# Sums of decayed keys off the matrix engine, the suffix sum carried in its bank, and separate even and odd instruction lists

**Trace summary.** The page is one execution under the profiler, slowest core; times in us unless marked ns, Lnnn a source line. Parts: engine busy times, 40 slices in busy tenths (PEclk is TensorE's granted clock), DMA queues, the critical chain, the costliest instruction groups (busy, mean ns, idle before and its releaser), DMA issues.

```text
span 623.8 us, 10522 instructions; the slowest of 8 cores (614.1 to 623.8 us)
## 1 busy us (share of the span) xinstructions
PE 559.0 (90%) x3390; PEld 494.8 (79%) x3390; DVE 437.6 (70%) x581; ACT 327.9 (53%) x494; POOL 242.3 (39%) x167
## 2 busy tenths in 40 slices
PE   3689789999999999976877998998999997999993
PEld 0346668888878887755867998998999997999993
DVE  0566768788786878777899586566455689749762
ACT  2326746666666666554494741436566644433432
POOL 1005315554646556464580632286000346715000
PEclk9787978888888889989977998999999999999997
DMA  7994243424332433360423313352433565797501
GB/s 232 331 356 145 76 167 102 126 76 136 111 122 101 136 103 105 102 206 1 142 78 139 99 69 136 136 176 95 136 136 136 203 205 185 217 299 250 197 1 69
DMA packets 19686, 91.04 MB, mean 146 GB/s; under 512 B 3232, under 2 KB 3232, under 8 KB 12848
## 3 DMA queue, kind: packets, MB, share of 16 engines
q1 hardware_dynamic: 18768, 85.12, 40.8%
q0 software_dynamic: 576, 4.19, 2.1%
q10 hardware_dynamic: 288, 1.05, 0.6%
HBM read 89.30 MB, written 1.05 MB: 145 GB/s over the span
## 4 chain that ended last, share of the span: by engine, by line
PE 72%; DVE 11%; issue 5%; ACT 5%; DMA 5%; SPq 1%; DVEq 0%; ACTq 0%
PE ps L729 12%; PE ps L730 11%; PE ps L731 11%; PE ps L614 4%; PE ps L615 4%; PE ps L616 4%; PE ps L668 4%; DMA ada_w<-ada 4%; PE ps L669 4%; PE ps L670 4%; DVE w_lo L1353 3%; PE ps L604 2%; PE ps L583 1%; DVE m_sum L1498 1%; PE ps L829 1%
## 5 line engine op out<-in xcount | busy, mean ns | idle before, releaser
L1353 DVE TENSOR_TENSOR w_lo<-stage,w_hi 128x1024 fp32r<-128x1024 f32 x82 | 127.4, 1581 | 49.4 <-ACT w_hi L996 49.3
L996 ACT ACTIVATE w_hi<-stage 128x1024 fp32r<-128x1024 f32 x82 | 85.3, 1057 | 100.4 <-PE ps L731 90.7
L729 PE MATMUL ps<-h_own_hi,w_hi 128*128 128x256 f32 (+1 forms) x384 | 111.6, 291 | 8.0 <-DVE w_lo L1353 5.2
L1717 POOL TENSOR_TENSOR m_sum<-m_sum,m_part 128x512 f32<-128x512 f32 x63 | 84.2, 1345 | 75.0 <-ACT m_part L1005 74.6
L730 PE MATMUL ps<-h_own_lo,w_hi 128*128 128x256 f32 (+1 forms) x384 | 110.6, 288 | 0.0
L731 PE MATMUL ps<-h_own_hi,w_lo 128*128 128x256 f32 (+1 forms) x384 | 110.2, 287 | 0.0
L729 PEld LDWEIGHTS ps<-h_own_hi,w_hi 128*128 128x128 f32 x384 | 74.6, 194 | 9.0 <-issue 8.9
L731 PEld LDWEIGHTS ps<-h_own_hi,w_lo 128*128 128x128 f32 x384 | 74.6, 194 | 0.0
L730 PEld LDWEIGHTS ps<-h_own_lo,w_hi 128*128 128x128 f32 x384 | 74.2, 193 | 0.1
L1005 ACT ACTIVATE m_part<-ps,scale_bwd 128x512 f32<-128x512 f32 x56 | 38.1, 685 | 39.0 <-DVE m_sum L1366 35.5
L668 PE MATMUL ps<-kw_hi,xn_hi 128*128 128x512 f32 x112 | 48.9, 436 | 5.8 <-ACT m_part L1005 4.9
(11 more groups left out here) (261 smaller groups left out, 1444.3 us busy)
## 6 DMA issues: line engine op xcount, KB each, us to landing
stage<-chunks SPq DMA_DIRECT2D x41, 1024.0 KB, 5.5
xs<-xr SPq DMA_DIRECT2D x17, 512.0 KB, 5.9
ada_w<-ada SPq DMA_DIRECT2D x8, 1024.0 KB, 15.2
xt<-xt SPq DMA_DIRECT2D x16, 512.0 KB, 7.0
xr_s<-xr SPq DMA_DIRECT2D x13, 512.0 KB, 3.3
gate_w<-ada POOLq DMA_DIRECT2D x4, 1024.0 KB, 7.6
gk_in<-gk SPq DMA_DIRECT2D x9, 256.0 KB, 6.7
wk_in<-wk SPq DMA_DIRECT2D x4, 512.0 KB, 20.8
```

The costliest lines, as they stand in the source:

```text
L729: pe.matmul(bank, lhs[0], rhs[0], start=first, stop=False)
L996: act.activation(w_hi[n % 2][:, :, cols], stage[n % STAGES][:, :, cols], ACT.Copy).then_inc(chunk_hi, 1)
L1353: dve.tensor_tensor(w_lo[n % 2][:, :, cols], stage[n % STAGES][:, :, cols], w_hi[n % 2][:, :, cols].bitcast(F32), ALU.subtract).then_inc(c ...
L1717: pool.tensor_tensor(m_sum[1][:, c, :], m_sum[1][:, c, :], m_part[n % 2][:, :], ALU.add).then_inc(m_bwd_added, 1)
```

**Timings so far.**

| | before |
|---|---|
| median of 3 runs | 621.77 us (617.73 to 631.03) |
| the profiled execution: time, span | 625.38 us, 623.8 us |
| spans of the 8 cores | 614.5, 614.7, 615.0, 615.2, 614.1, 615.9, 621.8, 623.8 us |
| granted clock of the 8 cores | 0.962, 0.957, 0.955, 0.956, 0.958, 0.955, 0.917, 0.909 |
| busy on the slowest core | PE 559.0 (90%), DVE 437.6 (70%), ACT 327.9 (53%), POOL 242.3 (39%) |
| chain that ended last | PE 72%, DVE 11%, issue 5%, ACT 5%, DMA 5% |

**Reference program.**

```python
h = rms_norm(x, g_pre) * (1.0 + scale) + shift
k = h @ w_k                                   # 512 columns, 4 heads of 128
la = log_sigmoid(lr @ gk_up + gk_bias) / 16   # decay logs, same shape as k
# state that enters a core's tokens, forward (backward is its mirror):
#   sum over earlier tokens j of  exp(sum of la behind j) * k_j  (outer) v_j
# with v_j = h_j @ w_v, and h_j = xn_j * h_scale + h_shift
```

**Change tried.** The suffix sum's bank is no longer begun anew for each pair with the sum of all logs nearer. It stays, scaled by 1 or 0 in place between pairs. The plain sum of the decayed keys is added on VectorE and GpSimd (from two buffers `dec`), and summed over partitions with two matmuls once, in the next stage. Products by row tiles are then 8 in a pair, not 9. The lists of ScalarE and VectorE in the far tiles are written apart for even and odd `it`, and TensorE's suffix stands ahead of the logits in even rounds.

```diff
 def m_before(it):   # b = (it - 3) // 2
-    ... range(CS * b + 2, CS * b + 4) if it % 2 else range(CS * b + 7, CS * b + CS)
+    ... range(KT * b + 2, KT * b + 4) if it % 2 else range(KT * b + 6, KT * b + KT)
 def m_behind(it):   # b = (it - 2) // 2
-    ... range(CS * b + 4, CS * b + 7) if it % 2 else range(CS * b, CS * b + 2)
+    ... range(KT * b + 4, KT * b + 6) if it % 2 else range(KT * b, KT * b + 2)
# TensorE
 def suffix(t):
-    pe.wait_ge(acc_ready, b + 1)
-    if s: farther_r x la_hi[0], farther_r x la_lo[0]
-    else: ones_r x acc_hi, ones_r x acc_lo          (start=True)
-    nearer_r x la_hi[s], nearer_r x la_lo[s]
+    if s:   wait dec_ready t;                rest = farther_r
+    elif t: wait sum_kept b, farther_ready b; rest = farther_kept
+    if t:   rest x la_hi[1 - s], rest x la_lo[1 - s]
+    nearer_r x la_hi[s] (start=(t == 0)), nearer_r x la_lo[s]
 def far_product(n):
-        if c == 0:
-            pe.matmul(bank, ones_r[:, :], hi, start=(e == 0), stop=False)
-            last = pe.matmul(bank, ones_r[:, :], lo, start=False, stop=(e == 1))
 # rounds
+    if it % 2 == 0 and 2 <= it < FAR: suffix(it - 1)
     gate_logits(it)
-    if 1 <= it < FAR: suffix(it - 1)
+    if it % 2 and it < FAR: suffix(it - 1)
     keys(it); low_rank(it + 1)
-    m_behind products; spread_rstd(it + 2)
+    odd: one m_behind product; spread_rstd(it + 2); the other.  even: as before
 # next stage, behind the first key chunk
+    pe.wait_ge(kd_fwd_added, SLOTS)
+    pe.matmul(ps[:, KD_BANK[0]], ones[:, :], m_sum[0][:, 0, :], start=True, stop=True)
+    pe.wait_ge(kd_bwd_step, 2 * SLOTS)
+    pe.matmul(ps[:, KD_BANK[1]], ones[:, :], m_sum[1][:, 0, :], start=True, stop=True)
# ScalarE
 def decay(t):
-    act.wait_ge(kw_ready, t)
-    act.activation(dec[:, :], ps[:, S_BANK], ACT.Exp, scale=1.0 / NORMALIZER)
+    act.wait_ge(kw_ready, t - 1); act.wait_ge(kd_paired, b)
+    act.activation(dec[s][:, :], ps[:, S_BANK], ACT.Exp, scale=1.0 / NORMALIZER)
+    if s and b + 1 < SLOTS:
+        act.activation(ps[:, S_BANK], ps[:, S_BANK], ACT.Copy, scale=vecs[:, V_KEEP + b + 1:...])
+even it: split_xn(it-1), product, decay(it-1), log_abs, log_exp, split_kw(it-1), log_ln,
+         sum_squares, log_hi, 3 products, low_rank_hi(it+1), split_h(it+2)
+odd it:  decay(it-1), log_abs, log_exp, split_kw(it-1), log_ln, split_xn(it-1), split_gk,
+         sum_squares, log_hi, product, low_rank_hi(it+1), 2 products, split_h(it+2), product
-         acc_hi <- acc (once in a pair)
# VectorE
+even it: product, split_h(it+1), product, add_bias, decay_keys(it-1), inverse_rms, split_rows(it-1),
+         diagonal, split_kw(it-1), log_decay, log_lo, 2 products, norm_xt(it+2), low_rank_lo(it+1)
+odd it:  product, add_bias, product, decay_keys(it-1), add_kd_fwd, split_h(it+1), diagonal, log_decay,
+         split_kw(it-1), split_gk, split_rows(it-1), log_lo, product, norm_xt(it+2), low_rank_lo(it+1), product
+add_kd_fwd: m_sum[0][:, 0, :] += kd_pair * fwd share
# GpSimd, in a pair
-    acc_lo = acc - acc_hi; acc += la (twice); acc *= keep
+    kd_pair = dec[0] + dec[1]; kd_bwd = kd_pair * bwd share; m_sum[1][:, 0, :] += kd_bwd
+    farther_kept = farther_r * keep                 (128 x 128)
```

More of the change, by code:

```diff
@@ L211, in build_program @@
     la_lo = [a for a, _ in la_lo_place]
[L212 to L215, removed]
+    kd_pair = buf("kd_pair", [P, DK], START, TAIL)
+    dec_place = [place(f"dec{s}", [P, DK], START, TAIL) for s in range(2)]
+    dec = [a for a, _ in dec_place]
+    kd_bwd = buf("kd_bwd", [P, DK], START, TAIL)
+    farther_kept = buf("farther_kept", [P, P], START, TAIL, F32R)
     KW = 4
@@ L330, in build_program @@
     la_ready, la_hi_ready, la_lo_ready = sem("la_ready"), sem("la_hi_ready"), sem("la_lo_ready")
-    acc_hi_ready, acc_ready, acc_summed = sem("acc_hi_ready"), sem("acc_ready"), sem("acc_summed")
+    sum_kept, farther_ready = sem("sum_kept"), sem("farther_ready")
+    kd_paired, kd_fwd_added, kd_bwd_step, kd_summed = (sem(n) for n in (
+        "kd_paired", "kd_fwd_added", "kd_bwd_step", "kd_summed"))
     suffix_done, dec_ready, kd_ready, kw_hi_ready, kw_ready = (sem(n) for n in (
@@ L703, in _ @@
                     far_product(n)
+                if it % 2 == 0 and 2 <= it < FAR:
+                    suffix(it - 1)
                 if it < FAR:
@@ L707, in _ @@
                     key_shift(range(4, KT))
-                if 1 <= it < FAR:
+                if it % 2 and it < FAR:
                     suffix(it - 1)
@@ L713, in _ @@
                     low_rank(it + 1)
[L714 to L717, removed]
+                behind = list(m_behind(it))
+                if it % 2:
+                    for n in behind[:1]:
+                        far_product(n)
+                    if it + 2 < FAR + 1:
+                        spread_rstd(it + 2)
+                    for n in behind[1:]:
+                        far_product(n)
+                else:
+                    for n in behind:
+                        far_product(n)
+                    if it + 2 < FAR + 1:
+                        spread_rstd(it + 2)
             own_low_rank()
@@ L773, in _ @@
                 if d == 0:
-                    pe.wait_ge(m_part_ready, CS * SLOTS)
+                    pe.wait_ge(m_part_ready, KT * SLOTS)
+                    pe.wait_ge(kd_fwd_added, SLOTS)
+                    pe.matmul(ps[:, KD_BANK[0]], ones[:, :], m_sum[0][:, 0, :], start=True, stop=True).then_inc(kd_summed, 1)
+                    pe.wait_ge(kd_bwd_step, 2 * SLOTS)
+                    pe.matmul(ps[:, KD_BANK[1]], ones[:, :], m_sum[1][:, 0, :], start=True, stop=True).then_inc(kd_summed, 1)
                     pe.wait_ge(lr_own_ready, 1)
@@ L1002, in bwd_share @@
                     act.wait_ge(m_bwd_added, n - 1)
[L1003 to L1007, removed]
-                before = list(m_before(it))
[L1009 to L1013, removed]
+                b, c = n // KT, n % KT
@@ new lines, in bwd_share, with low_rank_hi, log_abs @@
+                act.activation(m_part[n % 2][:, :], ps[:, m_bank(n)], ACT.Copy, scale=scale_bwd[:, b, c:c + 1]).then_inc(m_part_ready, 1)
+            def low_rank_hi(t):
+                act.wait_ge(lr_done, t + 1)
+                if t >= 1:
+                    act.wait_ge(z_done, t)
+                act.activation(lr_split[:, :], ps[:, R_BANK, 0:P], ACT.Identity, bias=lr_shift[:, :]).then_inc(lr_hi_ready, 1)
+            def log_abs(t):
+                act.wait_ge(z_ready, t + 1)
+                if t >= 1:
+                    act.wait_ge(la_ready, t)
+                act.activation(soft[:, :], la[t % 2][:, :], ACT.Abs).then_inc(abs_ready, 1)
@@ new lines, in log_exp, with log_ln, log_hi @@
+            def log_exp(t):
+                act.wait_ge(abs_ready, t + 1)
+                act.activation(soft[:, :], soft[:, :], ACT.Exp, scale=-1.0).then_inc(exp_ready, 1)
+            def log_ln(t):
+                act.wait_ge(exp_ready, t + 1)
+                act.activation(soft[:, :], soft[:, :], ACT.Ln, bias=one_col[:, :]).then_inc(soft_ready, 1)
+            def log_hi(t):
+                act.wait_ge(la_ready, t + 1)
+                if t >= 2:
+                    act.wait_ge(suffix_done, t)
+                act.activation(la_hi[t % 2][:, :], la[t % 2][:, :], ACT.Copy).then_inc(la_hi_ready, 1)
@@ new lines, in _ @@
+            low_rank_hi(0)
+            split_wk(range(2, KT))
+            act.wait_ge(k_shift_done, 3)
+            act.activation(k_shift[:, :], ps[:, M_BANK[1]], ACT.Copy).then_inc(k_shift_hi, 1)
+            for it in range(FAR - 1):
+                before, behind = list(m_before(it)), list(m_behind(it))
+                if it % 2 == 0:
+                    if it >= 2:
+                        split_xn(it - 1)
+                        for n in before[:1]:
+                            bwd_share(n)
+                        decay(it - 1)
+                    log_abs(it)
+                    log_exp(it)
+                    if it >= 2:
+                        split_kw(it - 1)
+                    log_ln(it)
+                    sum_squares(it + 4)
+                    log_hi(it)
+                    for n in before[1:]:
+                        bwd_share(n)
+                    for n in behind:
+                        bwd_share(n)
+                    low_rank_hi(it + 1)
+                    if it + 2 < FAR:
+                        split_h(it + 2)
+                else:
+                    decay(it - 1)
+                    log_abs(it)
+                    log_exp(it)
+                    split_kw(it - 1)
+                    log_ln(it)
+                    split_xn(it - 1)
+                    split_gk(it // 2 + 1)
+                    sum_squares(it + 4)
+                    log_hi(it)
+                    for n in before[:1]:
+                        bwd_share(n)
+                    low_rank_hi(it + 1)
+                    for n in before[1:]:
+                        bwd_share(n)
+                    for n in behind[:1]:
```

(173 more changed lines are left out.)

160 lines of the change are left out of this document (61 added, 99 removed).

**Estimate beforehand.** The prediction took TensorE to bound the far tiles, busy throughout on the slowest core at a granted clock of 0.81. From 621.8 us it took 6.1 us and a little from order: 615.0 us, range 607 to 621.

**After the run.** The kernel now needs 1.1% less time.

| | before | after |
|---|---|---|
| median of 20 runs each | 626.51 us (617.73 to 653.94) | 617.88 us (609.61 to 641.16) |
| ratio, with 95% interval | | 0.9889 (0.9849 to 0.993) |
| the profiled execution: time, span | 625.38, 623.8 us | 609.79, 608.2 us |
| span of core 0, granted clock | 614.5 us, 0.962 | 605.9 us, 0.957 |

The change makes the kernel 1.1% faster, 6.9 us on 621.8. The ratio leaves out executions in which one die ran at a lower clock and over 1% longer, so it is not the quotient of the two medians. The two profiled executions differ by more than 1.1%: before, cores 6 and 7 had a granted clock of 0.81 for much of the far tiles, and after, no core had. So core 0, whose granted clock over the far tiles is 0.98 in both, is compared from here on.

A forecast was written before the change was run, and what follows sets the result against it.

The forecast's parts named there:

- The dropped matmuls, 7.8 us, all on the path: Far tiles, TensorE: 30 matmuls of 512 columns go, 0.26 us each in the throttled stretch, 7.8 us, all on the path.
- The two float32 sums added, 1.7 us: TensorE, behind the first key chunk: two plain float32 products against ones are added, 4 passes in about 1.7 us.
- The arithmetic priced by itself: 6.1 us saved: TensorE: matmuls dropped, 7.8 us, against float32 products added, about 1.7 us; net 6.1 us come off.
- none of this bounds: Far tiles: changed work on the engines that pass sums on and on GpSimd does not bound the throttled core; no size.
- about a tile's time to spare: Far tiles: the new dependencies (kept bank, kept mask, two decay buffers) each have about a tile's time to spare.
- could gain up to the 1.7 us in 40: Far tiles: the new order of the lists could gain up to the 1.7 us in 40 that core 0 idles.
- cannot gain on a core whose TensorE is already full: Far tiles: the new order of the lists gains nothing on a core whose TensorE is already full.
- a little: Ends of the far-tile stage: a little gained from the new order, beyond the 6.1 us; no separate size given.
- a way to the slow side by stalls of the new order: Reordered lists leave TensorE waiting 1.5 us in each of 14 tiles: 21 us added, about 637 us; slower by over 2%: 0.07.

**Why the prediction was right in its time and wrong in one step.**

**The main cause.** The kernel became 1.1% faster (ratio 0.9889, 0.9849 to 0.993) because a pair of far tiles, in a stage that TensorE bounds, is shorter: at a granted clock of 1.00 it takes 28.3 us instead of 30.5 us. Two things make this, fewer matmuls and the new instruction lists. With the new lists kept and four matmuls put back for each pair, a pair took 29.0 us: the matmuls are 0.7 to 0.9 of the 2.2 us. The rest comes only with the new lists. With the new arithmetic in the old lists a pair took 31.7 us and the kernel 645.5 against 637.4 us, 1.3% slower than before. So the arithmetic alone does not bring the gain. The new lists with the old arithmetic were not run.

**The dropped matmuls, 7.8 us, all on the path.** On the path: right with the new lists, wrong with the old ones, where four matmuls put back for each pair cost nothing. The size was 0.26 us each from a core at a granted clock of 0.81; on a core at full clock they stand 0.227 us apart, and the 24 in these tiles are 5.4 of the 11.0 us that 13 tiles lost (195.2 to 184.2 us on core 0). The Trainium skill, "TensorE: Matmul & The Clock Gate", section "Wait — 56ns, not 53.3ns?", puts the distance for 512 columns at 215.7 ns at 2.4 GHz; the trace has 227 ns in the stage at a granted clock of 1.00, and the measurement decides.

**The two float32 sums added, 1.7 us.** Right in size: with each done four times over, one took 0.86 us, and the gate logits behind them began 5.0 us later for 5.1 us of work. How much of this reaches the end of the kernel is not shown.

**The arithmetic priced by itself: 6.1 us saved, with "none of this bounds" the core and "about a tile's time to spare" for the new dependencies.** This is the step that failed. The prediction counted the ones product as time only. It was also the one product that needs no split rows, and it stood first in its pair. With it gone and the lists unchanged, TensorE waited up to 2.2 us in each pair for the rows' low part (9.9 us between 90 and 245 us), and four matmuls put back in that place cost nothing (31.6 against 31.7 us a pair at a granted clock of 1.00). Splitting the rows earlier took that wait away and 0.5 us a pair with it, and left the kernel at 1.0043 of before: the next operand, the keys' low part, was late as well. It is what TensorE waits for most in the changed kernel too, 4.5 us in the same stretch, up to 3.1 us at a time.

**The new order "could gain up to the 1.7 us in 40" and "cannot gain on a core whose TensorE is already full".** In the sum the order stood at "a little", 0.7 us. That term was under-sized. TensorE's idle time on core 0 went from 8.40 to 4.71 us in 160. Against the same arithmetic in the old lists the order is worth far more: 28.1 to 28.3 against 31.7 us a pair, and 0.988 against 1.013 of the kernel before, some 16 us, though these two ratios come from two chips. The prediction had a way to the slow side by stalls of the new order; the stalls were real, but they belonged to the old one. Whether the order gains on a core that is held at a clock of 0.81 was not tested.

**What was not foreseen is what came back.** Core 0 gained 11.0 us in 13 tiles and 8.6 us in all. 1.7 us went to the sums. In the stage behind, TensorE's wait for VectorE's weight splits grew from 15.8 to 17.2 us; that this is where the last part went is a reading, not a test. The over-sized price of a matmul, the under-sized order and this loss cancelled: forecast 6.8 us, measured 6.9 us (1.1% of 621.8). That the two agree so closely is luck.

**What stays open.** Which part of the new order brings the most, and why the keys' low part comes late with the new arithmetic in the old lists. The traces show two candidates: one more ScalarE pass of 0.66 us over the kept bank ahead of the logs in even rounds, and VectorE's five operations on two columns, which take 3.6 us in a pair instead of 1.04 us where GpSimd's operations run beside them. The second is not what made the rows late: in a pair in which the five took 1.06 us, the rows' low part came no sooner. The Trainium skill, "GPSIMD Engine Reference", section "1. Specifications", says that GpSimd's SBUF interfaces are shared with VectorE and contend with VectorE instructions of two SBUF inputs; the 1.24 us operation beside a GpSimd add agrees with that, but no run here moved GpSimd's work alone.

**What to carry to other kernels.**

Before a matmul is counted as pure time, look at what its operands need and what the matmul behind it needs: one that can start early is also a cover, and when it goes, its successor must be made ready earlier. Where engines run fixed lists, price a removal by running it in the old order too; here that told a 1.3% loss from a 1.1% gain. And price it on a core at full clock too: on the slowest core, at 0.81, a matmul cost more and TensorE showed no idle time to gain. Where granted clocks differ between runs, compare stretches at the same clock.

**What the runs showed of the hardware that was not expected.**

A VectorE operation on 128 x 2 elements took 160 ns alone and up to 1.24 us while GpSimd ran a 128 x 512 add of 1.28 us, and a chain of five such operations grew from 1.0 us to 3.6 us. A float32 product of 512 columns against ones takes 0.86 us at full clock, against 0.227 us for the rounded kind. One of the two chips granted lower clocks: 0.86 to 0.93 as the mean of a core in most executions of the kernel before, against 0.95 to 0.96 for most cores of the other, and that kernel took 637.4 us on it and 624.6 us on the other. On the first chip core 0 had 0.89 to 0.94 from 90 to 250 us in the kernel with four matmuls put back and in the one with the sums four times over, and 0.96 to 1.00 in the one whose TensorE waited most.
